# Small stores and V's stores put into the feed-forward part, and output rows stored in pieces of 1, 1, 2, 2 and 2 tiles

### What does this kernel compute?

```python
def trunk_layer(x, kv_past, conv_past, ...):
    z = rmsnorm(x, g_mix) @ w_in
    q, k, v, u = jnp.split(z, [ATTN_WIDTH, 2 * ATTN_WIDTH, 3 * ATTN_WIDTH], axis=-1)
...
    if kv_past is None:
        o_attn = band_attention_prompt(q, k, v, rel_table)
        new_k, new_v = k[:, -w_keep:], v[:, -w_keep:]
...
    else:
        o_attn, new_k, new_v = band_attention_sample(q, k, v, kv_past[0], kv_past[1], rel_table)
    o_conv, new_conv = conformer_conv(u, conv_past, w_dw, b_dw, ln_g, ln_b)
    x = x + jnp.concatenate([o_attn, o_conv], axis=-1) @ w_out
    h = rmsnorm(x, g_ffn)
    x = x + (jax.nn.silu(h @ w_gate) * (h @ w_up)) @ w_down
    return x, new_k, new_v, new_conv
...
# u = a * sigmoid(g); causal depthwise conv of 31 taps over [conv_past, u]; LayerNorm; silu;
# new_conv = the last 30 rows of [conv_past, u].   y = rmsnorm(x, g_final)
```

### What does the change do?

The two stores of the convolution's input (30 columns and 4 columns, in separate outputs) become one: ScalarE copies both into `u_kept`, which is contiguous, and one output takes it. This store, the two copies of kept cache rows (DRAM to DRAM), V's store and the sample rows' store are issued between the weight loads of the feed-forward part. The wait for the convolution's stores, which kept `u` from being overwritten, goes. The output rows go out in five pieces, of 1, 1, 2, 2 and 2 tiles of 128x260, not in four of 2; SyncE issues the first, third and fifth, ScalarE the second and fourth.

```diff
+        u_kept = place(at, "u_kept", [P, FT, PAST + OWN_S])
...
-        Y_STEP = 2
+        Y_PIECES = [(0, 1), (1, 2), (2, 4), (4, 6), (6, 8)]
...
             sp.dma_start(xt_mid[:, :], x_t[:, 3, :]).then_inc(xt_in[1], 16)
-            sp.wait_ge(u_whole, FT)
-            sp.dma_start(u_out, u[:, :, U_TAIL:U_TAIL + PAST]).then_inc(u_sent, 16)
-            sp.dma_start(us_out, u[:, :, UW - OWN_S:UW]).then_inc(u_sent, 16)
-            sp.dma_start(ck_out, ck_part).then_inc(sent, 16)
-            sp.dma_start(cv_out, cv_part).then_inc(sent, 16)
             sp.wait_ge(unit_done, W_V + 2)
             load_bias(0, 0)
             load_bias(0, 1)
             sp.dma_start(sbias[:, :], s_bias).then_inc(cache_in[2], 16)
 
-            sp.wait_ge(v_ready, VT - 1)
-            sp.dma_start(v_out.rearrange("(t p) n -> p t n", p=P), v[:, 4:6, :]).then_inc(sent, 16)
             send_k(0)
             load_bias(1, 0)
             send_k(1)
             load_bias(1, 1)
-            sp.wait_ge(vs_ready, 1)
-            sp.dma_start(vs_out, v[0:OWN_S, VT - 1, :]).then_inc(sent, 16)
...
-            loads(W_OUT + SLOTS, UNITS)
-            for i in (0, 2):
-                k0, k1 = Y_STEP * i, Y_STEP * (i + 1)
+            loads(W_OUT + SLOTS, W_GU + 12)
+            sp.dma_start(ck_out, ck_part).then_inc(sent, 16)
+            loads(W_GU + 12, W_GU + 16)
+            sp.dma_start(cv_out, cv_part).then_inc(sent, 16)
+            loads(W_GU + 16, W_GU + 20)
+            sp.wait_ge(v_ready, VT - 1)
+            sp.dma_start(v_out.rearrange("(t p) n -> p t n", p=P), v[:, 4:6, :]).then_inc(sent, 16)
+            loads(W_GU + 20, W_GU + 24)
+            sp.wait_ge(vs_ready, 1)
+            sp.dma_start(vs_out, v[0:OWN_S, VT - 1, :]).then_inc(sent, 16)
+            sp.wait_ge(u_kept_ready, 1)
+            sp.dma_start(u_out, u_kept[:, :, :]).then_inc(sent, 16)
+            loads(W_GU + 24, UNITS)
+            for i in (0, 2, 4):
+                k0, k1 = Y_PIECES[i]
                 sp.wait_ge(y_dve, i + 1)
                 sp.dma_start(y_out[:, k0:k1, :], y_all[:, k0:k1, :]).then_inc(sent, 16)
...
             tap_products(0, 3)
+            act.activation(u_kept[:, :, 0:PAST], u[:, :, U_TAIL:U_TAIL + PAST], ACT.Copy)
+            act.activation(u_kept[:, :, PAST:], u[:, :, UW - OWN_S:UW], ACT.Copy).then_inc(u_kept_ready, 1)
             for t in range(4):
                 token_squares(t)
...
             pack_sample(14)
-            act.wait_ge(u_sent, 32)
             conv_high(0)
...
-            for k in range(0, KD, Y_STEP):
-                dve.wait_ge(x2_gained, k + Y_STEP)
-                tiles = xu[:, k:k + Y_STEP, PAST:PAST + W]
-                dve.tensor_tensor(y_all[:, k:k + Y_STEP, :], tiles, rstd[:, 0:W].unsqueeze(1).to_broadcast([P, Y_STEP, W]),
+            for k0, k1 in Y_PIECES:
+                dve.wait_ge(x2_gained, k1)
+                tiles = xu[:, k0:k1, PAST:PAST + W]
+                dve.tensor_tensor(y_all[:, k0:k1, :], tiles, rstd[:, 0:W].unsqueeze(1).to_broadcast([P, k1 - k0, W]),
                                   ALU.mult).then_inc(y_dve, 1)
```

More of the change, by code:

```diff
@@ L148, in build @@
 def build(nc, w_units, x_first, x_u, x_h, x_t, consts, band_bias, cache_kT, cache_v, s_bias, ck_part, cv_part,
-          y_out, k_out, v_out, vs_out, u_out, us_out, ck_out, cv_out):
+          y_out, k_out, v_out, vs_out, u_out, ck_out, cv_out):
     ctx = ExitStack()
@@ L318, in build @@
         k_sent = [sem(f"k_sent{i}") for i in range(2)]
-        sent, u_sent = sem("sent"), sem("u_sent")
+        sent, u_kept_ready = sem("sent"), sem("u_kept_ready")
         setup = sem("setup")
@@ L478, in _ @@
             sp.wait_ge(k_sent[1], 32)
-            sp.wait_ge(u_sent, 32)
-            sp.wait_ge(sent, 16 * 8)
+            sp.wait_ge(sent, 16 * 10)
         @block.gpsimd
@@ L1801 @@
     outs = {"y_out": (P, KD, W), "k_out": (AW, W), "v_out": (OWN, AW), "vs_out": (OWN_S, AW),
-            "u_out": (P, FT, PAST), "us_out": (P, FT, OWN_S), "ck_out": (kept, AW), "cv_out": (kept, AW)}
+            "u_out": (P, FT, PAST + OWN_S), "ck_out": (kept, AW), "cv_out": (kept, AW)}
     args = [nc.dram_tensor(n, in_maps[0][n].shape, F32, kind="ExternalInput").ap() for n in names]
@@ L1818 @@
             np.concatenate([res[c]["v_out"] for c in last]).reshape(1, 1, HALO, H, HD),
-            tokens(res[-1]["u_out"]).reshape(1, 1, PAST, AW),
+            tokens(res[-1]["u_out"][:, :, :PAST]).reshape(1, 1, PAST, AW),
             np.concatenate([r["ck_out"] for r in res] + [t[OWN:] for t in k]).reshape(1, 1, HALO, H, HD),
             np.concatenate([r["cv_out"] for r in res] + [r["vs_out"] for r in res]).reshape(1, 1, HALO, H, HD),
-            np.concatenate([tokens(r["us_out"]) for r in res])[DEC - PAST:].reshape(1, 1, PAST, AW))
+            np.concatenate([tokens(r["u_out"][:, :, PAST:]) for r in res])[DEC - PAST:].reshape(1, 1, PAST, AW))
```

### What does the profiler show before the change?

One profiled execution on the slowest core, in us unless ns is written; L12 is line 12 of the kernel. 1 busy time (PEld: TensorE's weight loads), 2 busy tenths in 40 slices (PEclk: granted clock), 3 DMA queues, 4 the chain that ended last, 5 costly groups with the idle time before them and its releaser, 6 DMA issues.

```text
span 385.9 us, 7212 instructions; the slowest of 8 cores (380.8 to 385.9 us)
## 1 busy us (share of the span) xinstructions
PE 373.7 (97%) x2910; PEld 354.6 (92%) x2910; DVE 247.3 (64%) x458; ACT 215.8 (56%) x374; POOL 105.6 (27%) x75
## 2 busy tenths in 40 slices
PE   8999999979999999999999999999999999999992
PEld 7899877869998988889999999999999999999992
DVE  3879929999885677746869975535534553353543
ACT  4596249974656767474655555445445454454431
POOL 1001110211312201000026554345345344334420
PEclk9999999998999999999999999999999999999998
DMA  7998889839589779774365655655655646667612
GB/s 164 327 317 216 215 68 282 182 94 253 154 208 269 200 153 319 205 172 148 138 219 168 193 186 171 206 171 171 202 174 174 205 166 194 192 206 215 190 42 110
DMA packets 23656, 73.73 MB, mean 191 GB/s; under 512 B 3492, under 2 KB 4132, under 8 KB 23496
## 3 DMA queue, kind: packets, MB, share of 16 engines
q1 hardware_dynamic: 19304, 58.06, 49.7%
q0 software_dynamic: 4032, 14.68, 16.5%
q10 hardware_dynamic: 288, 0.53, 0.4%
HBM read 71.07 MB, written 2.45 MB: 190 GB/s over the span
## 4 chain that ended last, share of the span: by engine, by line
PE 79%; ACT 6%; DMA 6%; DVE 5%; SPq 1%; issue 1%; POOL 1%; DVEq 0%
PE s_psum L582 10%; PE s_psum L574 10%; PE s_psum L575 10%; PE a_psum L574 8%; PE a_psum L575 7%; PE a_psum L582 7%; PE c_psum L574 5%; PE c_psum L575 5%; PE c_psum L582 5%; DMA w_hi<-w_units 4%; PE c_psum L788 2%; DMA w_raw<-w_units 2%; PE s_psum L746 2%; DVE y L1343 2%; PE s_psum L771 2%; ACT prods L1069 2%
## 5 line engine op out<-in xcount | busy, mean ns | idle before, releaser
L496 POOL TENSOR_TENSOR w_lo<-w_raw,w_hi 128x1024 fp32r<-128x1024 f32 x32 | 81.1, 2534 | 121.9 <-ACT w_hi L964 121.9
L964 ACT ACTIVATE w_hi<-w_raw 128x1024 fp32r<-128x1024 f32 x81 | 85.1, 1053 | 24.0 <-DMA w_raw<-w_units 23.9
L1296 DVE TENSOR_TENSOR w_lo<-w_raw,w_hi 128x1024 fp32r<-128x1024 f32 x49 | 63.2, 1290 | 35.4 <-ACT w_hi L964 35.0
L574 PE MATMUL s_psum<-f_hi,w_hi 128*128 128x260 f32 x160 | 39.4, 283 | 0.0
L575 PE MATMUL s_psum<-f_lo,w_hi 128*128 128x260 f32 x160 | 39.3, 283 | 0.0
L515 POOL DMA_DIRECT2D w_lo<-w_units x14 | 12.3, 880 | 96.0 <-ACT w_lo L969 81.1
L1343 DVE SCALAR_TENSOR_TENSOR y<-u,cst,y 128x256 f32<-128x256 f32 x72 | 30.2, 479 | 0.5
L575 PEld LDWEIGHTS s_psum<-f_lo,w_hi 128*128 128x128 f32 x160 | 30.2, 188 | 0.0
L1259 ACT ACTIVATE p_hi<-tmp 128x260 fp32r<-128x260 f32 x22 | 9.3, 422 | 37.1 <-DVE tmp L1687 37.1
L574 PEld LDWEIGHTS s_psum<-f_hi,w_hi 128*128 128x128 f32 x160 | 30.0, 188 | 0.0
L574 PE MATMUL a_psum<-a_hi,w_hi 128*128 128x256 f32 (+3 forms) x104 | 27.9, 300 | 0.0
(11 more groups left out here) (284 smaller groups left out, 1017.0 us busy)
## 6 DMA issues: line engine op xcount, KB each, us to landing
w_raw<-w_units SPq DMA_DIRECT2D x81, 512.0 KB, 3.5
w_hi<-w_units POOLq DMA_DIRECT2D x14, 512.0 KB, 9.2
w_lo<-w_units POOLq DMA_DIRECT2D x14, 512.0 KB, 7.5
comb<-band_bias SPq DMA_DIRECT2D x16, 320.0 KB, 7.6
xh<-x_h SPq DMA_DIRECT2D x4, 482.0 KB, 8.9
xt_halo<-x_t SPq DMA_DIRECT2D x1, 1536.0 KB, 10.7
cache<-cache_kT SPq DMA_DIRECT2D x1, 1024.0 KB, 7.2
cache<-cache_v SPq DMA_DIRECT2D x1, 1024.0 KB, 11.9
```

The lines of the kernel that those rows point to most:

```text
L496: pool.tensor_tensor(w_lo[:, n % SLOTS, :], w_raw[:, n % SLOTS, :], w_hi[:, n % SLOTS, :].bitcast(F32), ALU.subtract).then_inc(lo_done["po ...
L574: pe.matmul(out, wh, hi(k), start=start and k == kts[0], stop=False)
L964: act.activation(w_hi[:, n % SLOTS, :], w_raw[:, n % SLOTS, :], ACT.Copy).then_inc(hi_done, 1)
L1296: dve.tensor_tensor(w_lo[:, n % SLOTS, :], w_raw[:, n % SLOTS, :], w_hi[:, n % SLOTS, :].bitcast(F32), ALU.subtract).then_inc(lo_done["dve ...
```

### How long did it take before?

| | before |
|---|---|
| time, median of 3 runs | 384.62 us (384.21 to 387.16) |
| the profiled execution | 387.74 us, span of its slowest core (core 1) 385.9 us |
| spans of the 8 cores | 380.8 to 385.9 us |
| busy on core 1: TensorE, VectorE, ScalarE, GpSimd | 97%, 64%, 56%, 27% |
| TensorE's idle time on core 1 in front of the first matmul that waits for V's evacuation | 2.7 us, once |
| DMA on core 1 | 23656 packets, 73.73 MB, 3492 packets under 512 B |
| issue of the convolution's two stores and the two cache copies on SyncE | 44.48, 45.20, 45.91, 46.58 us |
| from issue to landing: `u_out` (60 KB), `us_out` (8 KB) | 8.6 us, 12.9 us |
| `v_out` (512 KB by the page), issued at | 87.97 us |
| output rows: the four vector operations | 2.53 us from 380.53 us |

### Did it help?

Run time stayed within half a per cent, down by 0.4%.

Over 20 executions each, the changed kernel takes 383.88 us (383.27 us at the least) and the kernel before 385.17 us (384.21 at the least). The ratio is 0.996, with an interval of 0.9946 to 0.9973: about 1.5 us faster (0.004 x 385.17). A second comparison, made later and on a chip of its own, gave 1.0004 (0.9990 to 1.0018): no difference.

The account below looks back on a forecast made before the run. The prediction took TensorE to bound the kernel, with a real hole only on the slowest core. From 384.6 us it took 1.5 us for that core, counting nothing for moved stores or output pieces: 383.1 us, between 381.8 and 384.6.

Parts of the forecast that it names:

- How much earlier the load lands: Core 1, weight load issued at 37.76 us and needing 15.47 us: expected to land some 5 us earlier, closing TensorE's hole.
- one way to TensorE: Core 1: late load holds ScalarE's tap products, VectorE's taps and V's evacuation end late, TensorE idles 2.73 us in 80 to 88.
- the crowd: Core 1, 48 to 56 us: small-run stores and cache copies keep DMA engines 77% busy at only 47 GB/s.
- one strong way to a slower kernel: Moved cache copies delay feed-forward weight loads, TensorE waits some 1.5 us at each: 386 us; slower by over 1% given 0.03.
- the sum: Whole kernel: 384.6 us less about 1.5 us, won on the slowest core, gives 383.1 us.
- a hole: Slowest core, 80 to 88 us: TensorE idle for 2.73 us; closing it worth 2.7 us plus about 2 us of clock.
- zero, give or take 0.3: End of kernel: first output piece leaves about 0.3 us earlier, last two keep 1.22 us of VectorE, one more operation precedes them.
- cores without a hole: Cores ending at 381.0 to 381.5 us; the slowest core of timed runs, near 382.8, was to gain about 1.5 us.
- Stores among the feed-forward weight loads: Feed-forward part: stores share the queue with weight loads landing in 3.5 us, several 2.88 us units ahead; no cost counted.

### Why was the prediction right, and which step missed?

**The outcome.** The forecast was 383.1 us with a range of 381.8 to 384.6, within 1% of before. Measured were 383.88 us against 385.17 (ratio 0.996, 0.9946 to 0.9973). The direction and the size of the gain, 1.5 us, were as forecast; the level was 0.8 us too low. The size is in part luck: a second comparison of the same two kernels, on another chip, gave 1.0004 (0.9990 to 1.0018), no gain at all, and the forecast said nothing that tells the two apart.

**The main cause: small runs that delay cast weight loads on some cores.** Before, the convolution's input was stored in 1024 runs of 120 and 16 bytes during V's projection. On the slowest core the DMA engines then moved 47 GB/s at a busy share of 0.77; a weight load took 15.47 us, ScalarE's tap products began at 54.22 us, and TensorE later stood idle for 2.73 us and lost clock (0.87 and 0.91). With the change the same core moved 214 GB/s there, its products began at 44.83 us, the hole was gone, and its span fell from 385.9 to 381.9 us. The experiments support this cause. With the stores moved and the output in four pieces as before, the kernel gained 0.4 us (0.9989, 0.9978 to 0.9999). With the small stores issued twice it lost 0.74% (1.0052 to 1.0095), the slowest core 3.3 us. The rival, that the five output pieces bring the gain, is out: alone they cost 0.4 us. And over eight traces the two cast loads ahead of the tap products are over 1.75 us apart on 8 of the 32 cores with the small runs beside them and on none of the 32 without. What no run shows is that all of the first comparison's 1.5 us is this: no part of the change was run alone in that set of executions, and V's store and the sample rows' store were moved in no run alone. The Trainium skill, page "DMA: Bandwidth & Descriptors", section "Specifications", says that below 512 bytes a transfer makes the DMA engine read, modify and write; the rate here agrees with runs of 120 and 16 bytes being slow, but no run varied the length alone around 512 bytes.

**How much earlier the load lands.** The prediction expected some 5 us on the slowest core. Between the two traces it is 9.4 us, but 3.1 us of that is there already in the load ahead, before the small stores are issued; the distance between the two loads fell from 7.56 to 1.25 us. The prediction gave this load one way to TensorE, by the taps and V's evacuation. There is a second one: an accumulating load of V's low weights lands late too and holds TensorE directly, for 0.40 us on that slowest core and 0.83 us on another.

**Small runs or cache copies: settled for the crowd.** The prediction named one strong way to a slower kernel, 386 us: that the copies from DRAM to DRAM made the crowd and would now delay the feed-forward part's weight loads. With only the convolution's store moved, the eight cores moved 194 to 214 GB/s in 48 to 56 us; with only the copies moved, 34 to 92. Both kernels took the same time, so this is shown for the rate and not for the microseconds.

**The size depends on late loads, which the sum took for granted.** The prediction took from one trace that the slowest core of a typical execution would have a hole. In that trace it had. In two later sets of executions, on two chips, the kernel before ran at 383.5 and 383.3 us, the median of its slowest core lay 0.9 and 0.6 us over the mean of its cores, and there was little to win: 0.4 us for the moved stores on one, and a ratio of 1.0004 for the whole change on the other. The crowd was there too, 45 to 119 GB/s in 48 to 56 us with only the output pieces changed, but there the tap products had begun by 47.2 us on all cores: the needed load had landed before or soon after the small stores began. Why loads were later in the first set stays open.

**The term that missed: the output in five pieces, "zero, give or take 0.3".** Alone it costs 0.4 us (ratio 1.0013, 1.0002 to 1.0024), on the mean core as on the slowest. VectorE needs 2.60 us for five operations and 2.53 for four, so it is not VectorE. The step that failed was to look at when the last operation ends. The transfer of 1.07 MB goes on after it, and with two pieces of 1040-byte rows in front it is slower: on one core 263, 348, 285 and 169 GB/s in successive microseconds instead of 372, 364 and 323. Whether it is the shorter rows, the fifth store, or the uneven split over the two issuing queues (0.67 and 0.40 MB in place of 0.53 each) was not separated. If the pieces cost 0.4 us in the first comparison too (from the first output operation to the end, its two traces have 5.64 and 6.07 us on the mean core), the moved stores gave some 1.9 us there, not 1.5. This is an estimate.

**Where 0.8 us of level came from.** The end of the sum was 381.0 to 381.5 us for "cores without a hole", plus 1.8 us to the time. The slowest of the changed kernel's eight cores has a median of 382.0 us: the maximum of eight lies over the typical core, whose mean is 381.4, and the pieces' 0.4 us are in it. The start was too low as well, 384.62 us from a median of three where 20 executions have 385.17. The two errors go the same way, and so the difference came out right.

**Stores among the feed-forward weight loads: free, as forecast.** The weight loads of 240 to 320 us take 3.4 to 4.8 us at the median of each core, against 3.4 to 4.4 before, and TensorE waits for none of them: between 200 us and the end its only wait of 0.1 us or more is the 0.5 us in the final norm, on all eight cores of both traces.

### What carries over to other kernels?

Look at the DMA share and GB/s of a stretch together: here a high share at a low rate (0.77 at 47 GB/s) was a crowd of short runs. In these runs such a store showed a price where a needed load was in flight with it, so the slowest of several cores paid it and it differed from one set of executions to the next. Gather it into long rows and issue it where loads have slack. A gain read from the slowest core of one trace holds for executions like that one; look at other executions, and other chips, before you count on it. At the end of a kernel, where the transfer outlasts the last operation, look at how fast it stays when the output is cut, and not only at how soon the first piece leaves.

### What was not expected of the hardware?

Small stores delayed a load that accumulates so far that it held TensorE directly. With the small stores doubled it took 17.7 us from issue to landing and TensorE stood for 5.07 us; in the kernel before it took 13.5 us on one core and TensorE stood for 0.83 us. After the long wait matmuls came 0.43 us apart in place of 0.23: from 64 to 70 us the granted clock was 0.50, the lower of TensorE's two levels, 1.2 GHz. And the same pair of kernels differed by 0.4% in one set of executions and by nothing in another, with intervals that do not meet. The changed kernel's mean core ended at 381.4 us in the first and at 380.9 in the second, so even its level moved by more than the 0.4 us that either part of the change is worth there.
